# Output norm weights folded into the activations instead of w_out, the gate products moved together, and two bias buffers instead of three

**Profiler page.** One profiled execution on the slowest core, in us unless ns is written; L12 is line 12 of the kernel. 1 busy time (PEld: TensorE's weight loads), 2 busy tenths in 40 slices (PEclk: granted clock), 3 DMA queues, 4 the chain that ended last, 5 costly groups with the idle time before them and its releaser, 6 DMA issues. The chain is left out here.

```text
span 1529.4 us, 30195 instructions
## 1 busy us (share of the span) xinstructions
PE 1367.2 (89%) x9894; PEld 724.9 (47%) x9895; DVE 614.0 (40%) x1813; ACT 345.9 (23%) x938; POOL 245.9 (16%) x291
## 2 busy tenths in 40 slices
PE   6999899999999998898969887779999999999892
PEld 2445566566667776444633222223444443333330
DVE  1524156676576665434633222222333333322233
ACT  1202235444434444300101111111111111111110
POOL 1000110005273320000001111111222222212120
PEclk9999889999999999999889988889999999999996
DMA  8312299999989999750087999999876999999976
GB/s 308 68 28 50 84 319 295 340 371 312 330 290 315 332 344 373 252 201 28 8 349 271 378 382 376 375 374 371 296 227 191 306 314 310 382 358 367 367 247 204
DMA packets 160681, 424.08 MB, mean 277 GB/s; under 512 B 48225, under 2 KB 51842, under 8 KB 134402
## 3 DMA queue, kind: packets, MB, share of 16 engines
q1 hardware_dynamic: 142928, 381.30, 68.4%
q0 software_dynamic: 14400, 38.82, 10.6%
q10 hardware_dynamic: 3250, 2.65, 0.5%
HBM read 395.25 MB, written 41.06 MB: 285 GB/s over the span
## 5 line engine op out<-in xcount | busy, mean ns | idle before, releaser
L2559 PE MATMUL ps_gu<-ring,mixT 128*32 128x512 f32 (+2 forms) x1664 | 364.6, 633 | 54.5 <-SPq L2317 53.6
L2559 PEld LDWEIGHTS ps_gu<-ring,mixT 128*32 128x32 f32 (+2 forms) x1664 | 125.0, 140 | 289.5 <-issue 253.6
L2578 PE MATMUL ps_y<-w_dn,aT_e 128*32 128x512 f32 (+2 forms) x832 | 175.9, 598 | 4.4 <-DVE aT_e L2473 2.4
L1509 PE MATMUL ps_kT<-ident,ring 128*128 128x128 f32 x1024 | 141.8, 281 | 10.2 <-DVE ring L1132 5.7
L1509 PEld LDWEIGHTS ps_kT<-ident,ring 128*128 128x128 f32 x1024 | 114.4, 144 | 68.4 <-ACT ring L967 34.7
L2471 DVE TENSOR_TENSOR act_in<-sil,ps_gu 128x256 f32<-128x256 f32 x48 | 20.2, 421 | 289.8 <-ACT sil L2391 289.8
L2343 POOL DMA_INDIRECT kT<-h_dram,idx x50 | 51.9, 1037 | 504.1 <-DVE idx L2432 504.1
L1132 DVE COPY ring<-ps_kT 128x512 f32<-128x512 f32 x128 | 88.3, 689 | 80.5 <-PE ps_kT L1509 78.2
L2391 ACT ACTIVATE sil<-ps_gu 128x256 f32<-128x256 f32 x48 | 18.4, 383 | 392.0 <-PE ps_gu L2559 392.0
L2347 POOL DMA_INDIRECT sums_dram<-qT,sidx x48 | 76.5, 1593 | 147.8 <-DVE qT L2481 143.9
L2578 PEld LDWEIGHTS ps_y<-w_dn,aT_e 128*32 128x32 f32 (+2 forms) x832 | 55.4, 132 | 93.4 <-issue 85.7
(11 more groups left out here) (525 smaller groups left out, 1687.9 us busy)
## 6 DMA issues: line engine op xcount, KB each, us to landing
ring<-in_cache_k SPq DMA_DIRECT2D x256, 256.0 KB
ring<-in_cache_v SPq DMA_DIRECT2D x256, 256.0 KB, 4.7
ring<-in_w_gate_e SPq DMA_DIRECT2D x64, 1024.0 KB
ring<-in_w_up_e SPq DMA_DIRECT2D x64, 1024.0 KB
w_dn<-in_w_down_e SPq DMA_DIRECT2D x64, 1024.0 KB
w_in<-in_w_in SPq DMA_DIRECT2D x8, 1028.0 KB, 15.7
sums_dram<-w_dn SPq DMA_DIRECT2D x1, 4608.0 KB, 22.2
ring<-in_w_out SPq DMA_DIRECT2D x2, 2048.0 KB, 14.1
```

Of the source, the lines that this page charges most:

```text
L1509: last = pe.transpose(ps_kT[:, j % 2, e * PAGE:(e + 1) * PAGE], k_places[n % RING][:, e * DA + j * P:e * DA + (j + 1) * P], m.ident[:, :])
L2559: last = pe.matmul(ps_gu[at, :].rearrange("p (g n) -> p g n", g=2), xgT[:, u, k, at], w_gu[:, place, :, k, :].rearrange("p s g n -> p (s g ...
L2578: last = pe.matmul(ps_y[at, n, :], aT[:, j, at], w_dn[:, place, j, n * 512:(n + 1) * 512].rearrange("p s n -> p (s n)"), start=(j == 0), s ...
```

**Starting point.**

| what | before |
|---|---|
| time, median of 3 (lowest to highest) | 1532.3 us (1531.07 to 1535.34) |
| the profiled execution: its time, its span | 1531.07 us, 1529.4 us |
| TensorE busy in the span | 1367.2 us (89%) |
| VectorE, ScalarE, GpSimd busy | 614.0, 345.9, 245.9 us |
| DMA, mean over the span | 277 GB/s |
| stretch 611 to 623 us: TensorE, VectorE busy; granted clock; DMA share | 10.92, 1.46 us; 1.00; 0.98 |
| stretch 623 to 636 us: the same | 10.29, 9.20 us; 0.89; 0.73 |
| stretch 636 to 641 us: the same | 2.35, 1.28 us; 0.95; 0.00 |
| stretch 641 to 654 us: the same | 12.67, 4.68 us; 1.00; 0.92 |
| first `glu` block, TensorE | starts 615.68 us, 3.65 us |
| table load of ScalarE ahead of the gate sigmoids | 1.28 us |
| VectorE's wait in the mixing stage for the router weights | ends 656.02 us |

**Computes.**

```python
def ssm_branch(u, h0_re, h0_im, p):
    y, h_last = s5_scan(u, h0_re, h0_im, p)
    z = jax.nn.gelu(y)
    out = z * jax.nn.sigmoid(z @ p['w_glu'].astype(jnp.float32) + p['b_glu'].astype(jnp.float32))
    return out.astype(u.dtype), h_last
...
    mix = jnp.concatenate([rms_norm(attn, p['attn_out_norm_w']), rms_norm(ssm, p['ssm_out_norm_w'])], axis=-1)
    x = x + (mix @ p['w_out']).astype(x.dtype)
    ffn = moe_ffn(rms_norm(x, p['norm_ffn_w']).reshape(bsz * length, D_MODEL), p)
```

**Patch.**

- The norm weights are no longer multiplied into `w_out` in the attention stage. In the mixing stage VectorE multiplies them into the eight tiles of `mixT`, and TensorE waits for each tile in its first pass. The squares are taken before that, from the same tiles.
- `w_out` is loaded with one transfer, after the last scores, and TensorE waits for it at the start of the mixing stage.
- `glu(0)` and `glu(1)` stand in turn 64, `glu(2)` and `glu(3)` in turn 65, on two PSUM banks in turn; `glu(2)` waits for the gate of `glu(0)`, and `glu(3)` for that of `glu(1)`. ScalarE takes the gates in turns 65 and 66 instead of after the loop.
- The product with the gates goes into `mixT` again and not into `kT`; VectorE begins with it when all four gates are there.
- The bias rows have two buffers instead of three, and each is loaded one pair of groups later.
- GpSimd clears `xg` (the memory of `kT`) after the mean squares and not after the last product with `w_out`.

```diff
--- before.py
+++ after.py
@@ -608,7 +608,6 @@
     SKIP_AT = BLOCK_AT + BLOCK_STEP * (N_GB - 1) + 9
     U_AT, Y_AT = 4, BLOCK_AT + BLOCK_STEP + 7
     TURNS = max(N_GRP + LAG + 5, SKIP_AT + 4)
-    GLU_AT = (SKIP_AT + 1, N_GRP + LAG - 1, N_GRP + LAG + 1, N_GRP + LAG + 3)
 
     y_scr = nc.dram_tensor("y_scr", (DS, L * NCH), F32, kind="Internal").ap()
 
@@ -637,7 +636,7 @@
     m.w_gu = ring[:, :].rearrange("p (s g k n) -> p s g k n", g=2, k=KD, n=DE)
     m.w_out = ring[:, 0:KD * D].rearrange("p (k n) -> p k n", k=KD)
     m.w_gu_s = m.w_gu[:, RING_W - 1].rearrange("p g k n -> p (g k n)").rearrange("p (k n) -> p k n", k=KD)
-    m.ws_in = nc.alloc_semaphore("ws_in")
+    m.w_out_in, m.ws_in = nc.alloc_semaphore("w_out_in"), nc.alloc_semaphore("ws_in")
 
     with ExitStack() as scope:
         sb = lambda *args: scope.enter_context(nc.sbuf_tensor(*args))
@@ -646,7 +645,7 @@
         k_places = [ring[:, i * PLACE:(i + 1) * PLACE] for i in range(RING)]
         kT_grp = ring[:, RING * PLACE:RING * PLACE + KT].rearrange("p (i j n) -> p i j n", i=2, j=HP)
         v_places = [ring[:, (RING + i) * PLACE + KT:(RING + i + 1) * PLACE + KT] for i in range(RING)]
-        bias = sb("bias", [2 * N_PART * NH, 3, COLS], BF16)
+        bias = sb("bias", [2 * N_PART * NH, 2, COLS], BF16)
         part_rows = sb("part_rows", [2 * N_PART * NH, HP, 4, DEC_S], F32)
         part_of = sb("part_of", [2 * N_PART * NH, HP, 4, DEC_S], BF16)
         neg_cnT = sb("neg_cnT", [NH, T_S], F32)
@@ -722,12 +721,11 @@
         ps_t = ps("ps_t", [P, 512], F32)
         ps_o = ps("ps_o", [P, 512], F32)
         ps_a, ps_b, ps_c = ps_s, ps_t, ps_o
-        glu_bank = [ps_a[:, :], ps_b[:, :], ps_kT[:, 0, :], ps_kT[:, 1, :]]
         y_bank = [(bank, slice(GB * NCH + i * NCH, GB * NCH + (i + 1) * NCH)) for bank in (ps_c, ps_b) for i in range(GB // 2)]
 
         k_in = [sem(f"k_in{i}") for i in range(RING)]
         v_in = [sem(f"v_in{i}") for i in range(RING)]
-        bias_in = [sem(f"bias_in{i}") for i in range(3)]
+        bias_in = [sem(f"bias_in{i}") for i in range(2)]
         parts_done, parts_sb, sgn_done, heads_done, q_zero, q_done = (
             sem(x) for x in ("parts_done", "parts_sb", "sgn_done", "heads_done", "q_zero", "q_done"))
         cT_mm, c_ready, new_mm, new_max, exp_new, pTn_mm, pTn_sb, nv_mm, acc_set = (
@@ -750,7 +748,6 @@
         last_s_done, fin_tr, fin_sb, fin_out = (sem(x) for x in ("last_s_done", "fin_tr", "fin_sb", "fin_out"))
         y_written = [sem(f"y_written{k}") for k in range(KS)]
         y_back = [sem(f"y_back{k}") for k in range(KS)]
-        w_out_in = [sem(f"w_out_in{i}") for i in range(2)]
         skip_done, z_done, glu_s, glu_mm, gate_done = (sem(x) for x in ("skip_done", "z_done", "glu_s", "glu_mm", "gate_done"))
 
         def pages(sp, cache, place, arrived, n):
@@ -787,11 +784,11 @@
 
                 def bias_rows(q):
                     b, at = divmod(2 * q, GPS)
-                    if q >= 3:
-                        sp.wait_ge(sc_mm, q - 2)
+                    if q >= 2:
+                        sp.wait_ge(sc_mm, q - 1)
                     for s in range(2):
-                        sp.dma_start(bias[s * N_PART * NH:(s + 1) * N_PART * NH, q % 3, :],
-                                     m.bias_scr[b].rearrange("a h g k -> (a h) (g k)")[:, (at + s) * COLS:(at + s + 1) * COLS]).then_inc(bias_in[q % 3], 16)
+                        sp.dma_start(bias[s * N_PART * NH:(s + 1) * N_PART * NH, q % 2, :],
+                                     m.bias_scr[b].rearrange("a h g k -> (a h) (g k)")[:, (at + s) * COLS:(at + s + 1) * COLS]).then_inc(bias_in[q % 2], 16)
 
                 def u_rows(s):
 
@@ -806,26 +803,22 @@
                 key_pages(2)
                 bias_rows(1)
                 value_pages(1)
-                bias_rows(2)
                 value_pages(2)
                 for i in range(N_GRP):
                     if i + RING < N_GRP:
                         key_pages(i + RING)
                     if i >= LAG and i + RING - LAG < N_GRP:
                         value_pages(i + RING - LAG)
-                    if i >= 2 and i % 2 == 0 and i + 4 < N_GRP:
-                        bias_rows(i // 2 + 2)
+                    if i >= 2 and i % 2 == 0 and i + 2 < N_GRP:
+                        bias_rows(i // 2 + 1)
                     if 0 <= i - U_AT < L:
                         u_rows(i - U_AT)
                     for k in range(KS - 1):
                         if i == Y_AT + 2 * BLOCK_STEP * k:
                             y_out(sp, k)
                 sp.wait_ge(kT_mm, HP * N_GRP)
-                for i in range(2):
-                    ks = slice(i * KD // 2, (i + 1) * KD // 2)
-                    if i:
-                        sp.wait_ge(sc_mm, N_PAIR)
-                    sp.dma_start(m.w_out[:, ks, :], a["w_out"][0, i * D // 2:(i + 1) * D // 2].rearrange("(k p) n -> p k n", p=P)).then_inc(w_out_in[i], 16)
+                sp.wait_ge(sc_mm, N_PAIR)
+                sp.dma_start(m.w_out, a["w_out"][0].rearrange("(k p) n -> p k n", p=P)).then_inc(m.w_out_in, 16)
                 sp.wait_ge(v_used, N_GRP - 1)
                 for i, name in enumerate(("w_gate_s", "w_up_s")):
                     sp.dma_start(m.w_gu_s[:, :, i * DE:(i + 1) * DE], a[name][0].rearrange("(k p) n -> p k n", p=P)).then_inc(m.ws_in, 16)
@@ -1055,7 +1048,7 @@
 
                     bias_of = m.columns[:, m.col["b_glu"] + c:m.col["b_glu"] + c + 1]
                     act.wait_ge(glu_mm, c + 1)
-                    act.activation(gates[:, c, 0:SEQ], glu_bank[c], ACT.Sigmoid, bias=bias_of).then_inc(gate_done, 1)
+                    act.activation(gates[:, c, 0:SEQ], (ps_a, ps_b)[c % 2][:, :], ACT.Sigmoid, bias=bias_of).then_inc(gate_done, 1)
 
                 act.wait_ge(cT_mm, 1)
                 act.copy(neg_cnT[:, :], ps_o[0:NH, 0:T_S])
@@ -1111,12 +1104,16 @@
                         act.wait_ge(fin_tr, 1)
                         act.copy(st_out[0:NG, 0, :], ps_b[0:NG, 0:P])
                         act.copy(st_out[:, 1:3, :], ps_b[:, P:3 * P].rearrange("p (a x) -> p a x", a=2)).then_inc(fin_sb, 1)
-                act.wait_ge(glu_s, 1)
-                for c in range(KS):
-                    act.activation(gates[:, c, SEQ:T], ps_c[:, c * T_S:(c + 1) * T_S], ACT.Sigmoid,
-                                   bias=m.columns[:, m.col["b_glu"] + c:m.col["b_glu"] + c + 1])
-                for c in range(KS):
-                    gate(c)
+                    if turn == SKIP_AT + 2:
+                        act.wait_ge(glu_s, 1)
+                        for c in range(KS):
+                            last = act.activation(gates[:, c, SEQ:T], ps_c[:, c * T_S:(c + 1) * T_S], ACT.Sigmoid,
+                                                  bias=m.columns[:, m.col["b_glu"] + c:m.col["b_glu"] + c + 1])
+                        for c in range(2):
+                            gate(c)
+                    if turn == SKIP_AT + 3:
+                        for c in range(2, KS):
+                            gate(c)
 
             @block.vector
             def _(dve):
@@ -1153,13 +1150,6 @@
                     dve.drain()
                     dve.tensor_copy(streams[:, 0, 0:1], neg_max[:, b, PPS:PPS + 1])
                     dve.tensor_copy(streams[:, 0, 1:2], row_sum[:, b, PPS:PPS + 1]).then_inc(streams_done, 1)
-
-                def weights_scaled(i):
-
-                    dve.wait_ge(w_out_in[i], 16)
-                    for k in range(i * KD // 2, (i + 1) * KD // 2):
-                        c = m.col["mix_out"] + k
-                        dve.tensor_scalar(m.w_out[:, k, :], m.w_out[:, k, :], m.columns[:, c:c + 1], None, ALU.mult)
 
                 def streams_back(b):
 
@@ -1439,12 +1429,8 @@
                         kT_copy(turn, 1)
                     if n_out % 2 == 0 and 0 <= n_out < N_GRP:
                         gathered(n_out // 2)
-                        if n_out == N_GRP - 4:
-                            weights_scaled(0)
                         if n_out % GPS == GPS - 2:
                             streams_out(n_out // GPS)
-                        if n_out == N_GRP - 2:
-                            weights_scaled(1)
                     if at_stream(turn, 1) is not None:
                         finished(at_stream(turn, 1))
                     if turn % 2 == 0 and 2 <= turn <= N_GRP:
@@ -1491,9 +1477,10 @@
                         turned_back(block_of(turn, 4))
                     if skip_of(turn) is not None:
                         skip(skip_of(turn))
+                dve.wait_ge(gate_done, KS)
+                dve.wait_ge(glu_mm, KS)
                 for c in range(KS):
-                    dve.wait_ge(gate_done, c + 1)
-                    tt(gates[:, c, :], gates[:, c, :], z[:, c, :], ALU.mult)
+                    tt(z[:, c, :], z[:, c, :], gates[:, c, :], ALU.mult)
 
             @block.tensor
             def _(pe):
@@ -1517,8 +1504,8 @@
                     if n % 2 == 0:
```

(37 more changed lines are left out.)

**Effect.** Run time went up by 0.87%.

| | before | after |
|---|---|---|
| time, median of 5 | 1532.3 us (1530.28 to 1536.31) | 1547.7 us (1543.95 to 1552.09) |
| ratio | | 1.0087, 95% interval 1.0063 to 1.011 |
| span of the profiled execution | 1529.4 us | 1551.5 us |
| mean granted clock in it | 0.949 | 0.939 |

The change makes the kernel 0.87% slower, about 13 us (0.0087 x 1532.3).

A forecast was written before the change was run, and what follows sets the result against it. It took two chains of handovers between TensorE, VectorE and ScalarE as the bound, not weight transfers. Attention end +3 us and mixing start +2 us gave +5 us, plus 0 to 3 for the clock: 1538.0 us, range 1534.0 to 1542.5.

The forecast's parts named there:

- the third bias buffer is worth nothing: Bias row loads: the wait for their scores is already implied by that for the key transposes, so 0 us.
- the end of the attention stage: Gate products ahead of the last values block leave the reduction bare; gate multiplies end near 643 against 639.9: +3 us.
- the start of the mixing stage: VectorE scales each tile before TensorE uses it; the first half ends near 9.0 us instead of 7.1: +2 us.
- the clock: Idle gaps of TensorE, as ahead of the third gate block (1.7 us), can cost clock: 0 to 3 us in all.
- The rival of the router weights: Clock stays full and VectorE's router-weight wait, ending at 656, swallows the 2 us: 1535.3 us; within 0.3%, chance 0.33.
- Scaling w_out no more: Attention stage: dropping VectorE's 5.5 us scaling returns nothing, because products set the end before.

**Why the prediction was wrong.**

The forecast was slower, 1538.0 us in a range of 1534.0 to 1542.5; the kernel took 1547.7 us. The step that failed is "the third bias buffer is worth nothing", a term put at 0. Giving the changed kernel its three buffers back made it 6.2 us faster (13.4 - 7.2 us over before). With them it took 7.2 us over before (3.7 to 10.7), which the forecast of 5.7 us (1538.0 - 1532.3) fits. The direction was right, and so were the end of the attention stage and, in kind, the start of the mixing stage.

**The main causes.** Two, of like size. First, the four gate products moved together put the last values block and the reduction of the last sequence behind them: moved alone they cost 6.6 us (0.24% to 0.62%), and with the third and fourth product spread again behind the values, on the same two banks, the loss fell to 2.5 us (-0.05% to 0.37%). Of that fall about 2 us may be a scaling of w_out that only the first of these two kernels leaves open, and a small cost of having two banks instead of four is not excluded. The order and the banks together have the surer figure: two kernels that do not scale w_out, one with the gate products together on two banks and one with them spread on four, lie 6.4 us apart. Second, the bias rows come late: with two buffers and the later load alone the kernel took 3.5 us more (0.01% to 0.45%), and giving the changed kernel its three buffers back took its loss from 0.87% to 0.47%. The norm weights on the activations cost nothing that can be measured (ratio 1.0005, 0.9977 to 1.0033).

**The bias buffers.** The prediction argued that the wait of the load for its scores was already implied by that of the key pages ahead of it. That is true of the waits: SyncE's queue waited for scores nowhere in the trace of the changed kernel. But it answers the wrong question. What the third buffer bought was time between issue and use: 18.2 us for the last pair before, 9.3 us after. The queue of SyncE issues a turn's eight page transfers, at about 0.5 us each, ahead of the rows, and the DMA engines were full all the while (share 1.05 from 600 to 612 us, at 391 GB/s), so TensorE stood idle for the rows for 3.2 us. With the rows put ahead of the pages of their turn, on two buffers, the waits vanished and the kernel was level with before (0.9986, 0.9963 to 1.0009). The Trainium skill, DMA: Bandwidth & Descriptors, Queues, rings and completion order, says that on each DMA engine descriptors are consumed in ring order. Rows issued behind pages then start behind them, which agrees with these two kernels; they cannot tell it from the earlier issue alone, as the rows put first were also issued 7.8 us earlier.

**The order of the gate products: right.** The prediction put the stage's end 3 us later, and with three bias buffers kept the changed kernel starts the mixing stage at 643.6 instead of 641.3 us, 2.3 us later. In the changed kernel as it is the third product also ran at part clock (5.4 us instead of 3.7), as the prediction allowed for.

**The first products of the mixing stage: right in kind, the clock left out.** A loss of 2 us by VectorE's order was forecast. In the changed kernel the mean squares start 10.7 us after the stage, against 7.0 us before, a loss of 3.7 us. Of these 1.7 us are TensorE's wait for the first scaled tile. The other 2.0 us are the clock: the first matmuls ran at a granted clock of 0.50, which is 1.2 GHz, and at that pace TensorE no longer had to wait for a later tile. Ahead of them it had been idle or nearly so for about 10 us (0.85 us busy of 10.4). One scaling took 0.56 us and not the estimated 0.4, but the fifth tile was ready 5.5 us after the stage's start, as forecast.

**The rival of the router weights.** The prediction allowed that VectorE's wait for them could swallow the loss. That wait did shrink, from 4.61 to 0.23 us, but it swallowed nothing: behind the mean squares TensorE was busy for 24.17 of 24.20 us before and for all of 23.80 us after. It was TensorE that set the time there, and its next wait ended 12.8 us later than before (688.0 against 675.2).

**The clock, mis-sized.** The prediction gave it 0 to 3 us. The trace of the changed kernel shows four stretches of 4 to 6.4 us at 0.50 to 0.69, each behind an idle time of TensorE. One of them, the third gate product, has its like before (5.3 us at 0.68); the other three do not. The fourth, at 688 us, stands in code that the change left alone: there a wait of 2.70 us was followed by half clock, and one of 2.71 us before by full clock, and about 3 us were lost. Over all 141 executions of the eight kernels, the mean clock is 0.947 for the kernel before and 0.943 for the changed one, and a fit with one slope for all gives 1.5 us for each 0.001 of mean clock. By it 6 us of the changed kernel's 12.6 us (its mean of 11 executions, 1546.9, over 1534.3) go with the lower clock and 6.6 us remain at equal clock. That is a correlation over executions, not an experiment. Two of the three new stretches stand behind idle times that the change makes or lengthens (for the bias rows, and in the bare reduction), so they belong to the price of the two causes; why the one at 688 us came is not shown. The Trainium skill, TensorE: Matmul & The Clock Gate, Part 1: The HAM clock gate, says that the throttled state is the default and activity releases it, and that the same kernel shows different numbers of matmuls at the lower clock in different runs. The first agrees with the four stretches. For the second no kernel was traced twice; the same third gate product behind the same wait of 1.7 us took 5.40 us in the changed kernel and 3.70 us in that with three bias buffers.

**Why the scaling was free.** Scaling w_out no more was forecast to return nothing, as the products set the end. That was a misreading of the kernel before: there VectorE's scaling held up the reduction until 630.9 us, and the last gate product stood behind a wait of TensorE of 2.2 us for it. With the scaling gone and the gates left in place the stage ended 3.2 us earlier, and the mixing stage gave back 3.3 us. The forecast of the stage's end was not hurt by this, since it followed the new order from the first gate product on, where no scaling stands.

**What stays open.** The two profiled executions differ by 22 us, the kernels by 13. From the first load of expert weights to the last loads of sums, 742.4 us passed before, 748.8 us in the changed kernel, and 745.5 to 749.9 us in all seven other traces, two of which belong to kernels no slower than before. So 6.4 of the 22 us lie in this stage, where the execution of before was quicker than all others; why that stage varies was not tried. Why one wait of 2.7 us is followed by half clock and another is not stays open too.

**What to carry to other kernels.**

A buffer's worth is the time between the issue of its load and its use: compare that time with what a transfer needs in a full queue, before a buffer is called spare. Small transfers that are needed soon go ahead of large ones in the same queue. When independent long work is moved ahead of a chain of short handovers, the chain is laid open at the stage's end, and TensorE can pay twice, with the idle time and with half clock behind it.

**What the runs showed of the hardware.**

An idle time of TensorE of 1.7 to 4.7 us could be followed by a low granted clock that cost another 1.7 to 3 us, but not always: 2.7 us of waiting at the same place was followed by a granted clock of 1.00 in one kernel and of 0.50 in another, and the product behind a wait of 1.7 us took 3.70 us in one and 5.40 us in another. Two transfers of 24 KB, issued while the DMA engines were at a share of 1.05, took 9.3 us from issue to use where nothing but they was waited for.
